# Expert layers in 26 tiles with gate/up weights loaded in halves, an eighth down slot, and layer 1's first weights requested in the conformer stage

## The diff under test

- The rows are cut anew: 26 tiles. The four fullest experts get 96 rows instead of 128, and each shares its tile with one expert of 32 rows.
- Gate/up weights are loaded in halves of 1 MB, each with a semaphore of its own; the half of a slot is free when the products that read it are done.
- Down weights get an eighth slot. Expert 4 goes to a new buffer (which holds the router's scratch before), and the shared down weights lie in slot 7, whose first expert is loaded once the shared output is done. That output moves from behind the gate/up product of the second tile to behind that of the third.
- Gate/up weights of experts 0 to 3 of layer 1 are requested in the conformer stage instead of in the expert stage.
- The 32 pieces of the shared first product are spread in another way: 11 ahead of the running sums of the choice (8 before), and 11 behind the first tile's gate/up product (8 before), with the tables of the choice among these, where they stood in the middle of that product.

```diff
 TOP, MID = FIXED + N_ONE, FIXED + N_ONE + N_TWO
-ORDER = "222422224124212241242214224"
-GU_SLOTS, DN_SLOTS = 6, 7
+ORDER = "22242422222224222224333344"
...
+    m.dnz = sb("dnz", [P, DN_PAIR // 2])
+    front = m.dnz[:]
-    m.act = sb("act", [P, F])
+    m.act = c.cst[:, C_MF:C_MF + F]
...
-    m.dn = [c.dn[:, DN_PAIR // 2 * i:DN_PAIR // 2 * (i + 1)] for i in range(4)] + [m.dny[:]] + [hT[:, DN_PAIR // 2 * i:DN_PAIR // 2 * (i + 1)] for i in range(2)]
+    m.dn = [c.dn[:, DN_PAIR // 2 * i:DN_PAIR // 2 * (i + 1)] for i in range(4)] + [m.dnz[:]] + [hT[:, DN_PAIR // 2 * i:DN_PAIR // 2 * (i + 1)] for i in range(2)] + [m.dny[:]]
...
+HALF = GU_PAIR // 4
+
+
+def load_gate_up_half(sp, a, m, layer, n, expert, part, landed):
+    cols = slice(HALF * part, HALF * (part + 1))
+    sp.dma_start(m.gu[n % GU_SLOTS][:, cols], a["gate_up"][ds(E * layer + expert, 1)].rearrange("e p n -> (e p) n")[:, cols]).then_inc(landed[part], 16)
+
+
 def load_gate_up(sp, c, a, layer, n, expert):
 
-    sp.dma_start(gate_up_slot(c, n), a["gate_up"][E * layer + expert]).then_inc(c.gu_landed[layer][n], 16)
+    for part in range(2):
+        sp.dma_start(gate_up_slot(c, n)[:, HALF * part:HALF * (part + 1)], a["gate_up"][E * layer + expert][:, HALF * part:HALF * (part + 1)]).then_inc(c.gu_landed[layer][n][part], 16)
...
+    first = {2: TOP, 4: MID}
+    made = [Tile((n, n + 1), (64, 64)) for n in range(0, FIXED, 2)]
+    one = FIXED
     for n in (int(x) for x in ORDER[FIXED // 2:]):
-        made.append((first[n], n))
-        first[n] += n
-    assert (first[1], first[2], first[4]) == (TOP, MID, E)
+        if n == 3:
+            made.append(Tile((one, first[4]), (96, 32)))
+            one, first[4] = one + 1, first[4] + 1
+        else:
+            made.append(Tile(tuple(range(first[n], first[n] + n)), (P // n,) * n))
+            first[n] += n
+    assert (one, first[2], first[4]) == (TOP, MID, E)
     return made
 
 
-def own_place(dve, c, m, out, at, n):
-
-    places = c.cst[:, C_IOTA:C_IOTA + P // n].unsqueeze(1).unsqueeze(1).broadcast_to([P, TT, n, P // n])
-    rank = m.rk[:, :, at].unsqueeze(3).broadcast_to([P, TT, n, P // n])
-    return dve.tensor_tensor(out[:].rearrange("p t (b s) -> p t b s", b=n), places, rank, ALU.is_equal)
+class Tile:
+
+    def __init__(self, cols, width):
+        self.cols, self.width, self.n = cols, width, len(cols)
+        starts = [sum(width[:i]) for i in range(self.n)]
+        self.rows = [slice(a, a + w) for a, w in zip(starts, width)]
+        self.table = slice(cols[0], cols[-1] + 1, cols[1] - cols[0])
+        step = min(64, *width)
+        self.pieces = [(i, slice(a, a + step)) for i, r in enumerate(self.rows) for a in range(r.start, r.stop, step)]
...
-            sp.dma_start(m.sg[:], a["router_w"][layer]).then_inc(w_landed, 16)
+            sp.dma_start(m.rwf, a["router_w"][layer]).then_inc(w_landed, 16)
             sp.dma_start(m.gux[:], a["sh_gate_up"][layer]).then_inc(sgw_landed, 16)
             sp.dma_start(m.dny[:], a["sh_down"][layer]).then_inc(sgw_landed, 16)
             for n in range(4):
-                if layer == 1:
-                    load_gate_up(sp, c, a, layer, n, n)
                 load_down(sp, a, m, layer, n, n, m.dn_landed[n])
-            load_any_gate_up(sp, a, m, layer, 4, 4, m.gu_landed[4])
+            for part in range(2):
+                load_gate_up_half(sp, a, m, layer, 4, 4, part, m.gu_landed[4])
             sp.wait_ge(tab_ready, 1)
+            load_down(sp, a, m, layer, 4, 4, m.dn_landed[4])
             pairs = overflow_pairs(sp, m)
-            for g, (col, n) in enumerate(plan):
+            for g, tile in enumerate(plan):
                 if g < FIXED // 2:
                     continue
+                n = tile.n
                 own = range(before[g], before[g] + n)
-                e = [sp.value_load(m.tab[0:1, col + i:col + i + 1], min_val=0, max_val=E - 1) for i in range(n)]
-                for i, at in enumerate(own):
-                    sp.wait_ge(gu_ps, home[at - GU_SLOTS] + 1)
-                    load_any_gate_up(sp, a, m, layer, at, e[i], m.gu_landed[at % GU_SLOTS])
-                    if at == FIXED + 1:
-                        sp.wait_ge(sgu_ps, 2)
-                        load_any_gate_up(sp, a, m, layer, 5, 5, m.gu_landed[5])
-                        load_down(sp, a, m, layer, 5, 5, m.dn_landed[5])
+                e = [sp.value_load(m.tab[0:1, col:col + 1], min_val=0, max_val=E - 1) for col in tile.cols]
+                for pair in range(0, n, 2):
+                    for part in range(2):
+                        for i in range(pair, pair + 2):
+                            sp.wait_ge(gu_ps, 2 * home[own[i] - GU_SLOTS] + part + 1)
+                            load_gate_up_half(sp, a, m, layer, own[i], e[i], part, m.gu_landed[own[i] % GU_SLOTS])
+                if g == FIXED // 2:
+                    for part in range(2):
+                        sp.wait_ge(sgu_ps, 2) if part else sp.wait_ge(sgu_half, 1)
+                        load_gate_up_half(sp, a, m, layer, 5, 5, part, m.gu_landed[5])
+                    load_down(sp, a, m, layer, 5, 5, m.dn_landed[5])
                 if g == FIXED // 2 + 1:
                     sp.wait_ge(shared_done, 1)
-                    load_down(sp, a, m, layer, 4, 4, m.dn_landed[4])
+                    load_down(sp, a, m, layer, DN_SLOTS - 1, behind_shared, m.dn_landed[DN_SLOTS - 1])
                     sp.dma_start(m.bc[:, 0, :], bc_row(a, (3, 9)[layer])).then_inc(m.bc_landed, 16)
                 for i, at in enumerate(own):
+                    if at == DN_SLOTS - 1:
+                        behind_shared = e[i]
+                        continue
                     if at >= DN_SLOTS:
                         sp.wait_ge(y_ps, 2 * home[at - DN_SLOTS] + 2)
                     load_down(sp, a, m, layer, at, e[i], m.dn_landed[at % DN_SLOTS])
...
+            pe.wait_ge(sgw_landed, 32)
+
+            def shared_in(lo, hi):
+                for i in range(lo, hi):
+                    j, k = 2 * (i // 16) + i // 4 % 2, 4 * (i // 8 % 2) + i % 4
+                    out = (pt if j < 2 else pa)[:, 0, T * (j % 2):T * (j % 2 + 1)]
+                    mm = pe.matmul(out, sgw[:, k, P * j:P * (j + 1)], c.hT[:, k, 0:T], start=i % 16 == 0, stop=i % 16 > 11 and k == KD - 1, skip_group_check=True)
+                    if i == 23:
+                        mm.then_inc(sgu_half, 1)
+                    if i % 16 == 15:
+                        mm.then_inc(sgu_ps, 1)
+
+            shared_in(0, 1)
             pe.wait_ge(lg_sb, 1)
             for t in range(TT):
                 mm = pe.matmul(pa[:, 1, E * t:E * (t + 1)], half[:, P * t:P * (t + 1)], c.cst[:, C_TWO:C_TWO + E], start=True, stop=True)
             mm.then_inc(lg_ps, 1)
-
-            def shared_in(j, ks=range(KD)):
-                out = (pt if j < 2 else pa)[:, 0, T * (j % 2):T * (j % 2 + 1)]
-                for k in ks:
-                    mm = pe.matmul(out, sgw[:, k, P * j:P * (j + 1)], c.hT[:, k, 0:T], start=k == 0, stop=k == KD - 1)
-                if j % 2 == 1:
-                    mm.then_inc(sgu_ps, 1)
+            shared_in(1, 2)
...
-            pe.wait_ge(sgw_landed, 32)
-            shared_in(0)
+            shared_in(2, 11)
...
-                pe.wait_ge(wb_ready, 1)
-                pe.wait_ge(sact_ready, 1)
...
+                if g == 0:
+                    pe.wait_ge(wb_ready, 1)
+                    pe.wait_ge(sact_ready, 1)
...
-            shared_in(2, range(4))
+            shared_in(16, 19)
             turn(0)
-            shared_in(2, range(4, KD))
+            shared_in(19, 21)
             pe.wait_ge(sgu_act, 1)
-            for g, (col, n) in enumerate(plan):
-                rows = [slice(P // n * i, P // n * (i + 1)) for i in range(n)]
+            for g, tile in enumerate(plan):
+                n = tile.n
                 own = range(before[g], before[g] + n)
                 pe.wait_ge(xt_act, g + 1)
                 pe.wait_ge(xt_dve, g + 1)
                 for k in range(KD):
-                    if g == 0 and k == 2:
+                    for at in own if k % 4 == 0 else ():
+                        pe.wait_ge(m.gu_landed[at % GU_SLOTS][k // 4], 16 * (at // GU_SLOTS) + 16)
+                    for i, rows in tile.pieces:
+                        mm = pe.matmul(pt[rows, 0, :], XT[:, k, rows], m.gu[own[i] % GU_SLOTS][:, 512 * k:512 * (k + 1)],
+                                       start=k == 0, stop=k == KD - 1)
+                    if k % 4 == 3:
+                        mm.then_inc(gu_ps, 1)
+                    if g == 0 and k == 4:
                         turn_parts()
-                    if g == 0 and k == 6:
-                        tables()
-                    for i, at in enumerate(own):
-                        if k == 0:
-                            pe.wait_ge(m.gu_landed[at % GU_SLOTS], 16 * (at // GU_SLOTS) + 16)
```

(125 more changed lines are left out.)

## What the kernel has to compute

```python
def moe_ffn(h, router_w, router_b, w_gate, w_up, w_down, s_gate, s_up, s_down):   # T = 256, d = 1024
    scores = jax.nn.sigmoid(h @ router_w)                        # 64 experts
    sel = scores + router_b
    ...                                                          # 4 of 8 groups of experts stay
    _, eidx = lax.top_k(jnp.where(emask, sel, -jnp.inf), TOP_K)  # TOP_K = 8 experts for each token
    gate = gate / jnp.sum(gate, axis=-1, keepdims=True) * 2.5
    ...
    # each expert, on its own tokens: 1024 -> 2 * 256 -> 1024
    return (jax.nn.silu(xb @ w_gate[e]) * (xb @ w_up[e])) @ w_down[e]
    ...
    shared = (jax.nn.silu(h @ s_gate) * (h @ s_up)) @ s_down     # one shared expert, on all tokens
    return routed + shared
```

## Where the time went without the edit

| | |
|---|---|
| time, median of 3 runs | 1638.44 us (1638.18 to 1638.46) |
| the profiled execution | 1638.06 us, span 1636.3 us |
| PE busy | 1510.7 us (92%) |
| DVE, ACT busy | 665.2 us (41%), 414.7 us (25%) |
| DMA | 529.90 MB, queue 1 busy 79.0% of 16 engines' span |

### One profiled run, no edit

The page is one execution under the profiler, slowest core; times in us unless marked ns, Lnnn a source line. Parts: engine busy times, 40 slices in busy tenths (PEclk is TensorE's granted clock), DMA queues, the critical chain, the costliest instruction groups (busy, mean ns, idle before and its releaser), DMA issues. The chain is left out here.

```text
span 1636.3 us, 19861 instructions
## 1 busy us (share of the span) xinstructions
PE 1510.7 (92%) x7574; PEld 791.3 (48%) x7574; DVE 665.2 (41%) x1334; ACT 414.7 (25%) x729; POOL 3.7 (0%) x6
## 2 busy tenths in 40 slices
PE   4999999999979799999989968996979999998995
PEld 2655565666445344444434427745434444453441
DVE  2677877778253122222222226836212222222222
ACT  4333333343031122212212221033112222221221
POOL 0000000000000000000000000000000000000000
PEclk9999999999989899999999988998989999999998
DMA  9766567636356899999999966408979999999994
GB/s 380 268 262 254 199 254 270 262 129 242 114 237 252 327 394 424 425 425 426 426 425 424 426 264 270 114 7 341 400 299 426 427 424 427 424 427 423 426 427 185
DMA packets 58202, 529.90 MB, mean 324 GB/s; under 512 B 6821, under 2 KB 10341, under 8 KB 15482
## 3 DMA queue, kind: packets, MB, share of 16 engines
q1 hardware_dynamic: 58106, 528.61, 79.0%
HBM read 526.45 MB, written 2.14 MB: 323 GB/s over the span
## 5 line engine op out<-in xcount | busy, mean ns | idle before, releaser
L1144 PE MATMUL pt<-gu,bc 128*32 128x512 f32 (+2 forms) x1408 | 297.6, 610 | 20.7 <-DMA gu<-in_gate_up 18.4
L388 PE MATMUL pa<-hT,gu 128*128 128x512 f32 (+1 forms) x512 | 198.3, 543 | 1.9 <-ACT hT L601 1.9
L1397 DVE TENSOR_REDUCE wsl<-pt 64x1 f32<-64x3 f32 (+2 forms) x128 | 20.2, 158 | 430.2 <-PE pt L1159 427.7
L1144 PEld LDWEIGHTS pt<-gu,bc 128*32 128x32 f32 (+2 forms) x1408 | 90.3, 127 | 180.5 <-issue 153.5
L1181 PE MATMUL pt<-dn,actT 128*64 128x512 f32 (+2 forms) x592 | 161.7, 600 | 0.0
L1415 DVE TENSOR_TENSOR ys<-pt,ys 128x512 fp32r<-128x512 f32 x108 | 74.7, 692 | 177.3 <-ACT ys L1243 177.3
L1144 PE MATMUL pt<-gux,bc 128*64 128x512 f32 (+1 forms) x320 | 145.4, 606 | 0.0
L1144 PE MATMUL pt<-guy,bc 128*64 128x512 f32 (+2 forms) x320 | 141.2, 594 | 3.4 <-DMA guy<-in_gate_up 3.4
L388 PEld LDWEIGHTS pa<-hT,gu 128*128 128x128 f32 x512 | 97.1, 191 | 91.2 <-issue 87.4
L1121 PE MATMUL pa<-ys,st 128*128 128x512 f32 x432 | 130.4, 424 | 2.9 <-DVE ys L1415 2.9
L1234 ACT ACTIVATE sg<-pt 128x256 f32<-128x256 f32 x54 | 20.7, 384 | 387.1 <-PE pt L1144 387.1
(11 more groups left out here) (344 smaller groups left out, 1726.1 us busy)
## 6 DMA issues: line engine op xcount, KB each, us to landing
gu<-in_gate_up SPq DMA_DIRECT2D x88, 2048.0 KB, 22.3
dn<-in_down SPq DMA_DIRECT2D x74, 1024.0 KB, 23.5
guy<-in_gate_up SPq DMA_DIRECT2D x20, 2048.0 KB, 22.2
gux<-in_gate_up SPq DMA_DIRECT2D x20, 2048.0 KB, 25.3
hT<-in_down SPq DMA_DIRECT2D x36, 1024.0 KB, 27.2
dn<-in_ada_rest SPq DMA_DIRECT2D x28, 1024.0 KB, 16.8
gu<-in_w_in SPq DMA_DIRECT2D x7, 3072.0 KB, 10.9
dny<-in_down SPq DMA_DIRECT2D x18, 1024.0 KB, 25.3
```

The lines of the kernel that those rows point to most:

```text
L388: mm = pe.matmul(out[:, 0:2 * T - t0], w[:, k, :], c.hT[:, k, t0:2 * T], start=k == 0, stop=k == KD - 1)
L1144: mm = pe.matmul(pt[rows[i], 0, :], XT[:, k, rows[i]], m.gu[at % GU_SLOTS][:, 512 * k:512 * (k + 1)], start=k == 0, stop=k == KD - 1)
L1397: dve.tensor_reduce(m.wsl[rows, :], pieces[rows, i, :], AX.X, ALU.add).then_inc(wsl_ready, 1)
```

## A guess before measuring

Weight transfers were taken to set the pace late in each expert phase, so time moves by DMA idle time and the tail. 1638.4 - 20 (idle) - 6 (tail) + 1 (later tables) = 1613 us, range 1604 to 1625.

## On the chip

Change in run time: -0.69%.

The changed kernel takes 1626.72 us (median of 4, 1626.22 to 1628.36) against 1638.31 us before (1638.08 to 1638.46): ratio 0.9931, 95% interval 0.9914 to 0.9948. That is 11.6 us less; 25 us less were forecast, with a range up to 1625 us. The profiled execution took 1628.36 us, span 1626.4 us; it was the slowest of the four, so the two profiles differ by 9.9 us of span and not by 11.6.

A forecast was written before the change was run, and what follows sets the result against it.

The forecast's parts named there:

- The transfers set the pace, so the time moves by idle time of the queue and by the tail behind it: Late in each expert phase DMA runs full at 424 to 427 GB/s; TensorE waits for weights only at the end.
- The slot takes out 8 us of idle time and 2 us of small gaps per layer: Near 0.80 DMA share, expert 4's down weights load with the table, ending a 10.5 us TensorE wait: 20 us in all.
- The tail gets 3 us shorter in each layer: At each expert phase's end, halves leave only half the last gate/up product after its last piece lands: 6 us in all.
- Tables issued later cost 0 to 2 us: Choice tables, issued about 3 us later behind the first tile, cost 0 to 2 us; the sum adds 1.
- One tile less and the prefetch give nothing: In each layer saved tile work becomes waiting for weights; prefetch only moves loads into idle time: near 0.
- An expert may spill: One of the four largest experts exceeds 96 tokens, spilling into a new pair: 30 us unhidden, 1643 us; slower: 0.06.

The follow-up runs named there:

- a second profile: The changed kernel run again with no edit, as base for follow-up runs: 1627.34 us, ratio 0.9922 against the kernel before.

## Looking back

### Why the prediction was right in direction and wrong in size

The main cause of the 11.6 us gained: the queue of weights no longer runs dry near the start of each expert phase. Behind the table of the choice each layer streams 187.5 MB of weights; the time of this stream beyond what its bytes take at the full rate fell from 15.0 and 14.7 us to 5.3 and 5.8 us in the two layers. In this kernel that needs both the eighth down slot and the halves: without the slot the kernel took 1643.4 us, with whole loads 1642.4 us, and with both 1627.3 us, against 1638.3 us before. The forecast was 25 us. The largest part of the shortfall: the halves themselves cost 4.7 us of transfer in each layer, 9.4 us in all, which the prediction left out.

Step by step, in the order of the argument:

- **The transfers set the pace, so the time moves by idle time of the queue and by the tail behind it.** Right, but the list lacked a third term, the rate, which the sum put at nothing. This is the step that failed. With the weights cut into halves a row is 8 KB and not 16 KB, and the rate late in an expert phase (the stretch from a layer's first request for its experts to its last scatter) went from 425.2 to 420.7 GB/s; two packets of 8 KB took 628 ns where one of 16 KB took 616 ns. With whole loads it was 424.9 to 425.1 GB/s again.
- **The slot takes out 8 us of idle time and 2 us of small gaps per layer.** The size was right: 9.7 and 8.9 us. The cause was half the story, and in that part luck. With the slot and whole loads, the idle time only moved: two loads for the fourth tile waited until the second tile had released a whole slot, and the requests behind them, expert 5's among them, waited too; the third tile then stood 9.0 us. With the first half released at half of a product, the queue goes on (3.3 us). The slot alone was credited with what took two parts of the change. It was also the change that put expert 5's request behind all four loads, where the kernel before had it behind two; whether the slot alone would do with the old order was not run.
- **The tail gets 3 us shorter in each layer.** It got 0.3 and 2.6 us shorter, 0.3 and 4.8 us in a second profile (1.6 and 2.9 us if counted from the very last packet). The product of the last tile did start earlier, 14 us ahead of the last landing where it had been 9, but the last down weights are what lands last, and TensorE now waits for them. In layer 0 it waited 2.0 us, its granted clock fell to 0.51, the lower of its two levels (1.2 GHz), and the down product took about 6 us where it had taken 3.6 us at 1.00. These are the windows of 4 us in which it fell, with a window of the same product before the change ahead of them (us, busy of PE, PEld, DVE, ACT, POOL, granted clock, DMA share, GB/s):

```profile
966.00:970.00 4.00, 3.20 (x28) 1.28 (x32) 0.57 (x2) 0.65 (x2) 0.00 (x0) 1.00 0.00 0
```

```profile
958.00:962.00 4.00, 1.78 (x12) 0.79 (x16) 0.03 (x1) 0.37 (x1) 0.00 (x0) 0.64 0.18 76
962.00:966.00 4.00, 4.00 (x24) 1.03 (x20) 0.48 (x1) 0.59 (x1) 0.00 (x0) 0.51 0.00 0
```

- **Tables issued later cost 0 to 2 us.** The stream restarts with the first weights that land behind the table. That came 1.0 and 2.7 us later, 3.7 in all. With the tables back where they stood before it came at 45.0 us in both layers again, yet the time stayed at 1627.0 us: the queue then stood idle a little later, at the loads that wait for the second tile. So the later tables cost nothing, and the loss is TensorE's. The second tile's product, which releases the next slots, started 57.4 us into the phase of layer 1 for 54.1 us, and 57.8 us with the tables early. Three pieces of the shared product taken from ahead of the first tile became waiting there (2.75 us for 1.14, as the tile starts only when VectorE is through with the chain of the choice, 35.2 us into the phase and 34.6 before) and work behind it. And behind that wait the granted clock was at its lower level for 3.4 us: the tile's first 20 matmuls of its gate/up product took 5.90 us, where in layer 0 of the same run, at the upper level, they took 4.51 us.

```profile
1140.58 5.90 PE L1196 MATMUL pt<-gu,bc 128*64 128x512 f32 x20 [2.75 <-issue]
```

```profile
1140.00:1150.00 10.00, 9.42 (x42) 3.65 (x43) 1.90 (x9) 1.14 (x2) 0.00 (x0) 0.83 0.00 0
```

- **One tile less and the prefetch give nothing.** Nothing contradicts it, and neither was tried alone. TensorE's waits for gate/up weights grew, as they should if tiles are not the limit; these are the waits of PE from 640 to 960 us (us in total, times, longest), before and after:

```profile
PE pt L1144 <- DMA gu<-in_gate_up: 9.3, 4, 3.8
PE pt L1144 <- DMA guy<-in_gate_up: 1.7, 1, 1.7
```

```profile
PE pt L1196 <- DMA gu<-in_gate_up: 13.9, 3, 11.2
PE pt L1196 <- DMA gux<-in_gate_up: 11.0, 4, 4.6
```

  The 8 MB that were asked for in the conformer stage left the queue at a share of 0.01 for the 20 us ahead of the table, where it had been full.
- **An expert may spill.** None did: no instruction of the spill loop is in the trace.

The sum with measured terms, for both layers: 18.6 us less idle time and 2.9 us less tail, against 9.4 us of rate and 3.7 us of later restart, is 8.4 us; with the 1.5 us between the phases it is the 9.9 us by which the two profiled spans differ. Halves can be kept to where a slot is waited for: with halves for the first 18 and the last 8 experts and whole loads between them the rate in the middle was 425 GB/s again, the queue did not run dry, and the kernel took 1624.0 us. Against the 1627.3 us with halves all along that is 3.4 us, a difference that is not clear of the noise.

### What to carry to other kernels

When a stream of loads sets the pace, a change has three prices there: idle time of the queue, bytes, and the rate that its packets reach; a finer cut buys the first with the last, so cut fine where a slot is waited for. A queue served in program order hands one blocked request on to all behind it, and after the first block is removed the next one stands in its place: two changes can hang on each other. Here all of the 11.6 us were gone, and 4 to 5 us more, as soon as either was left out; neither was added alone to the kernel before. Count what a wait is worth only after asking what the queue will wait for next.

### What the runs showed of the hardware

Halves cut by partitions, with the same number of requests of 1 MB and rows of 16 KB, ran at 231 to 242 GB/s with all DMA engines busy, and the kernel took 2362.7 us; a packet took 1170 ns for 616 ns. The Trainium skill, in "SBUF — State Buffer", section "Door 1: The DMA port swizzle", says that bandwidth depends on how many of 16 ports the partitions reach, and that bit 6 of the partition chooses between the two ports of a cluster; 64 neighbouring partitions then reach half of them. The run agrees: 0.55 to 0.58 of the 421 GB/s. That no run here cuts the partitions in another way leaves the ports as the likely cause and not a shown one.

Requests of 2 MB with rows of 16 KB gave 425.2 GB/s late in a phase, and requests of 1 MB with rows of 8 KB 420.7 GB/s, 1% less. A packet of 8 KB took 314 ns and one of 16 KB 616 ns. No run tells the size of the row from the number of requests. The Trainium skill, in "DMA: Bandwidth & Descriptors", section "Rules for kernel authors", asks for 128 partitions and at least 1 MiB to a request for the highest bandwidth. The runs agree in the main, with 420.7 GB/s at 1 MB, and show 425.2 GB/s where two thirds of the bytes come at 2 MB.
